# Start of a hybrid convolution / gating block: V's first weights as float32 with a VectorE cast, x of both tiles back to back, and the second tile's branch statistics summed on TensorE

**Profile.** The page is one execution under the profiler, slowest core; times in us unless marked ns, Lnnn a source line. Parts: engine busy times, 40 slices in busy tenths (PEclk is TensorE's granted clock), DMA queues, the critical chain, the costliest instruction groups (busy, mean ns, idle before and its releaser), DMA issues.

```text
span 1337.8 us, 19233 instructions; the slowest of 8 cores (1334.1 to 1337.8 us)
## 1 busy us (share of the span) xinstructions
PE 1317.7 (98%) x6559; PEld 608.6 (45%) x6559; DVE 790.3 (59%) x1347; ACT 514.7 (38%) x927; POOL 52.2 (4%) x64
## 2 busy tenths in 40 slices
PE   7999999999999999999999999999999999999997
PEld 5444444444444444444444444444444444444445
DVE  3689534535488845453657973644466785463356
ACT  4436411405464723040555461422336555121134
POOL 2000000000000000000000000000000000000000
PEclk9999999999999999999999999999999999999999
DMA  7954698444823479844590449976186056974003
GB/s 172 157 81 57 100 172 142 64 63 64 186 36 52 76 105 163 173 68 60 103 182 0 64 69 151 190 122 88 23 158 115 1 82 96 161 154 76 1 1 126
DMA packets 70959, 132.20 MB, mean 99 GB/s; under 512 B 2256, under 2 KB 22864, under 8 KB 70864
## 3 DMA queue, kind: packets, MB, share of 16 engines
q0 software_dynamic: 59328, 96.47, 49.1%
q1 hardware_dynamic: 11536, 34.50, 8.9%
HBM read 210.66 MB, written 16.78 MB: 170 GB/s over the span
## 4 chain that ended last, share of the span: by engine, by line
PE 92%; DMA 4%; DVE 1%; ACT 1%; issue 1%; DVEq 0%; POOL 0%; ACTq 0%; SPq 0%; POOLq 0%
PE PS L323 92%; DMA X<-xT 2%; DMA oT<-X 1%; DMA RING<-w_in 1%; ACT VH L537 0%; DVE HT L411 0%; ACT VH L534 0%; DVE ATY L399 0%; DVE X L399 0%; DVE X L794 0%; DVE ATY L473 0%; ACT VH L566 0%; DVE BNS L529 0%; DVE RL L719 0%; DVE BIAS L846 0%
## 5 line engine op out<-in xcount | busy, mean ns | idle before, releaser
L323 PE MATMUL PS<-HT,RING 128*128 128x512 bf16 x3072 | 678.4, 379 | 1.7 <-ACT VH L566 1.5
L323 PE MATMUL PS<-ATY,RING 128*128 128x512 bf16 (+2 forms) x2688 | 561.2, 369 | 3.9 <-DVE BIAS L846 2.6
L323 PEld LDWEIGHTS PS<-HT,RING 128*128 128x128 bf16 x3072 | 297.5, 98 | 359.6 <-issue 4.4
L323 PEld LDWEIGHTS PS<-ATY,RING 128*128 128x128 bf16 x2688 | 258.6, 98 | 300.6 <-issue 4.5
L687 DVE TENSOR_TENSOR X<-PS,X 128x512 f32<-128x512 f32 x312 | 213.6, 690 | 243.5 <-PE PS L323 242.1
L722 ACT ACTIVATE ATY<-RL 128x512 bf16<-128x512 f32 x256 | 160.8, 629 | 378.2 <-DVE RL L719 374.7
L719 DVE SCALAR_TENSOR_TENSOR RL<-PS,RSF 128x512 f32<-128x512 f32 x256 | 176.4, 690 | 189.9 <-PE PS L323 171.5
L390 DVE TENSOR_TENSOR SACC<-SACC,SQF 128x512 f32<-128x512 f32 x158 | 108.2, 685 | 11.8 <-ACT SQF L385 8.7
L385 ACT ACTIVATE SQF<-X 128x512 f32<-128x512 f32 x153 | 94.3, 624 | 39.3 <-DVE X L687 19.6
L407 ACT ACTIVATE HT<-X,PRM 128x512 bf16<-128x512 f32 x116 | 79.9, 715 | 66.7 <-DMA X<-xT 41.3
L385 ACT ACTIVATE SACC<-X 128x512 f32<-128x512 f32 x23 | 14.3, 620 | 172.6 <-PE PS L323 166.7
(11 more groups left out here) (96 smaller groups left out, 443.8 us busy)
## 6 DMA issues: line engine op xcount, KB each, us to landing
RING<-w_up POOLq DMA_DIRECT2D x16, 2048.0 KB, 17.9
RING<-w_down POOLq DMA_DIRECT2D x16, 2048.0 KB, 18.1
X<-xT SPq DMA_DIRECT2D x32, 512.0 KB, 9.7
oT<-X SPq DMA_DIRECT2D x28, 512.0 KB, 4.1
RING<-w_in POOLq DMA_DIRECT2D x9, 1024.0 KB, 17.2
RING<-w_out POOLq DMA_DIRECT2D x4, 2048.0 KB, 20.5
RING<-w_in POOLq DMA_DIRECT2D x3, 2048.0 KB, 17.3
RING<-w_in POOLq DMA_DIRECT2D x8, 512.0 KB, 18.0
```

The costliest lines, as they stand in the source:

```text
L323: ins = e.matmul(o, lhsT=l, rhs=r, start=st, stop=sp)
```

**Starting point.**

| | before |
|---|---|
| median of 3 runs | 1338.8 us |
| lowest | 1338.64 us |
| profiled execution, its own time | 1339.38 us |
| its span (slowest core) | 1337.8 us |
| spans of the 8 cores | 1334.1 to 1337.8 us |
| TensorE (PE) busy | 1317.7 us, 98% |
| VectorE (DVE) busy | 790.3 us, 59% |
| ScalarE (ACT) busy | 514.7 us, 38% |
| granted TensorE clock, mean of a core | 0.995 to 0.998 |
| chain that ended last | PE 92%, DMA 4%, DVE 1%, ACT 1%, issue 1% |

**Reference program.**

```python
def reference(x, norm1_g, w_in, conv_w, gmlp_ln_g, gmlp_ln_b, gmlp_ws, gmlp_bs,
              out_norm_conv_g, out_norm_gmlp_g, w_out, norm2_g, w_up, w_down, final_g):
    c = CONV_WIDTH                                         # 512
    h = rmsnorm(x, norm1_g[l])                             # x: (4, 8192, 1024) float32
    p = jnp.einsum('bsd,de->bse', h, w_in[l])              # 1024 -> 2560
    b_gate, c_gate, xc = p[..., 0:c], p[..., c:2*c], p[..., 2*c:3*c]
    u, v = p[..., 3*c:3*c + 512], p[..., 3*c + 512:]
    y_a = b_gate * causal_depthwise_conv(c_gate * xc, conv_w[l])   # width 3
    v = layernorm(v, gmlp_ln_g[l], gmlp_ln_b[l])
    y_b = u * spatial_gating(v, gmlp_ws[l], gmlp_bs[l])    # 128x128 mixing per head, chunk-causal, + bias
    y = jnp.concatenate([rmsnorm(y_a, out_norm_conv_g[l]),
                         rmsnorm(y_b, out_norm_gmlp_g[l])], axis=-1)
    x = x + jnp.einsum('bse,ed->bsd', y, w_out[l])
    h2 = rmsnorm(x, norm2_g[l])
    a = jax.nn.relu(jnp.einsum('bsd,df->bsf', h2, w_up[l]))        # 1024 -> 4096
    x = x + jnp.einsum('bsf,fd->bsd', a * a, w_down[l])
    return rmsnorm(x, final_g)
```

**Patch.** V's first weights have an input tensor of their own, laid out so that each partition reads its rows in one stretch. ScalarE issues four DMAs that bring them as float32 into the third x buffer, and VectorE casts them to bfloat16 in eight pieces. Before, GpSimd issued four casting DMAs. The x of tile 1 follows that of tile 0 on SyncE's queue (before: it waited for the third piece of V's weights); the halo columns come between them. The first weight quarter waits for the second piece of tile 1's x instead of the last. Twelve matmuls of the constant are put behind each of three steps of V's loop, and the 170 at the start become 120. In tile 1's V, three banks instead of two are worked on as data arrive. The halo's normalisation comes behind V of tile 0; the constants of the spatial gating come behind the second half of tile 0's convolution. For tile 1, `y_norm` (both branches) squares into `VH` in bfloat16 and sums with four matmuls, where VectorE added the float32 squares and one matmul summed. The host scheduler's estimate of DMA rates changes as well.

```diff
--- before.py
+++ after.py
@@ -103,7 +103,7 @@
                 if op.npred == 0:
                     ready[op.eng].append(op)
             t_free = {e: 0.0 for e in ENGS}
-            q_free = {"sp": 4.0, "pool": 8.0, "act": 4.0, "pe": 0.0, "dve": 0.0}
+            q_free = {"sp": 5.0, "pool": 8.0, "act": 5.0, "pe": 0.0, "dve": 0.0}
             seqs = {e: [o for o in ops if o.eng == e and o.seq] for e in ENGS}
             seq_at = {e: 0 for e in ENGS}
             order = []
@@ -133,7 +133,7 @@
                 if op.dma_key is not None:
                     t = max(q_free[op.eng], st + 2.0)
                     other = max(q_free[q] for q in ENGS if q != op.eng)
-                    left = op.nbytes / (225e3 if t < 24.0 else 295e3)
+                    left = op.nbytes / (320e3 if op.eng != "pool" else 295e3)
                     shared = max(0.0, min(other - t, 2.0 * left))
                     t += shared + left - shared / 2.0
                     q_free[op.eng] = t
@@ -237,6 +237,7 @@
     prm_d = nc.dram_tensor("prm", [128, NPRM], F32, kind="ExternalInput").ap()
     bsf_d = nc.dram_tensor("bsf", [128, 4, 128], F32, kind="ExternalInput").ap()
     wst_d = nc.dram_tensor("wst", [128, 8, 128], F32, kind="ExternalInput").ap()
+    wv = nc.dram_tensor("wv", [128, 8, 512], F32, kind="ExternalInput").ap()
     w_in = nc.dram_tensor("w_in", [D, 2560], F32, kind="ExternalInput").ap()
     w_out = nc.dram_tensor("w_out", [D, D], F32, kind="ExternalInput").ap()
     w_up = nc.dram_tensor("w_up", [D, 4096], F32, kind="ExternalInput").ap()
@@ -247,7 +248,7 @@
         return w.rearrange("(k p) n -> p k n", p=128)
 
     pieces = [None, (cut(w_in[:, 0:1024]), 1024), (cut(w_in[:, 1536:2048]), 512), (cut(w_out), 1024)]
-    wx, wv = cut(w_in[:, 1024:1536]), cut(w_in[:, 2048:2560])
+    wx = cut(w_in[:, 1024:1536])
     for p in range(4):
         pieces.append((cut(w_up[:, 1024 * p:1024 * (p + 1)]), 1024))
         pieces.append((cut(w_down[1024 * p:1024 * (p + 1), :]), 1024))
@@ -356,7 +357,7 @@
                 src = xT[m, :, 2 * MT * j:2 * MT * (j + 1)].rearrange("p (k t) -> p k t", k=2)
                 S.add("sp", lambda e, src=src, j=j: e.dma_start(out=X[xb][:, 2 * j:2 * j + 2, :], in_=src),
                       reads=list(reads), writes=[("X", xb, 2 * j), ("X", xb, 2 * j + 1)], dma_key=("xl", xb, j),
-                      nbytes=4 * 128 * 2 * MT)
+                      nbytes=4 * 128 * 2 * MT, seq=m < 2)
 
         def store_x(m, j, lo=0, hi=MT, tag=None):
             xb = m % 3
@@ -512,19 +513,21 @@
                 for k in range(8):
                     pe_group(banks, [(PS[banks[t]][:, :], HT[:, hm, k, t * 128:(t + 1) * 128], WV[:, k, 512:1024],
                                       k == 0, k == 7) for t in range(4)],
-                             reads=[("HT", hm, k), ("Wv", k // 2), ("Wq", 0, 2), ("Wq", 0, 3)])
+                             reads=[("HT", hm, k), ("Wv", k), ("Wq", 0, 2), ("Wq", 0, 3)])
+                    if k in (1, 3, 5):
+                        pe_group(6, [(PS[6][:, 0:128], ONESD[:, :], ONESD[:, :], True, True)] * 12, reads=[("const0",)])
             if m == 1:
                 for k in range(8):
-                    pe_group(banks[0:2], [(PS[banks[t]][:, :], HT[:, hm, k, t * 128:(t + 1) * 128], WV[:, k, 512:1024],
-                                           k == 0, k == 7) for t in range(2)],
-                             reads=[("HT", hm, k)] + [("Wv", q) for q in range(4)] + wk(0, (2, 3)))
+                    pe_group(banks[0:3], [(PS[banks[t]][:, :], HT[:, hm, k, t * 128:(t + 1) * 128], WV[:, k, 512:1024],
+                                           k == 0, k == 7) for t in range(3)],
+                             reads=[("HT", hm, k)] + [("Wv", q) for q in range(8)] + wk(0, (2, 3)))
             for u in range(2):
                 for t in (2 * u, 2 * u + 1):
                     bank = banks[t]
-                    if m > 1 or (m == 1 and u == 1):
+                    if m > 1 or (m == 1 and t == 3):
                         pe_group(bank, [(PS[bank][:, :], HT[:, hm, k, t * 128:(t + 1) * 128], WV[:, k, 512:1024],
                                          k == 0, k == 7) for k in range(8)],
-                                 reads=[("HT", hm, k) for k in range(8)] + [("Wv", q) for q in range(4)] + wk(0, (2, 3)))
+                                 reads=[("HT", hm, k) for k in range(8)] + [("Wv", q) for q in range(8)] + wk(0, (2, 3)))
                     if m < 2:
                         S.add("dve", lambda e, t=t, bank=bank: e.bn_stats(out=BNS[:, t, :], in_=PS[bank][:, :]),
                               reads=[("ps", bank)], writes=[("BNS", t)])
@@ -671,7 +674,15 @@
             mm_ = m % 2
             gbase, ebase = (GCONV, 0) if which == "a" else (GGM, 4)
             src, yk = ybuf(m, which)
-            sum_squares(src, yk, 4, ONESE)
+            if m == 1:
+                for c in range(4):
+                    S.add("act", lambda e, c=c: e.activation(out=VH[:, c, :], in_=src[:, c, :], func=AF.Square),
+                          reads=[yk[c]], writes=[("VH", c)])
+                for c in range(4):
+                    pe_group(SBANK, [(PS[SBANK][:, :], ONESE[:, :], VH[:, c, :], c == 0, c == 3)],
+                             reads=[("VH", c), ("const",)], seq=False, slack=0.4)
+            else:
+                sum_squares(src, yk, 4, ONESE)
             rs = nxt("rs", 2)
             S.add("dve", lambda e: e.scalar_tensor_tensor(
                 out=RS[rs][:, :], in0=MS[mm_][:, :], scalar=EPS, in1=PS[SBANK][:, :], op0=ALU.mult, op1=ALU.add),
@@ -800,15 +811,17 @@
 
         S.add("sp", lambda e: e.dma_start(out=PRM[:, :], in_=prm_d), writes=[("prm",)], dma_key=("misc", 0),
               nbytes=26624)
-        S.add("sp", lambda e: e.dma_start(out=XH, in_=xh), writes=[("YB", 0)], dma_key=("misc", 4), nbytes=131072)
         load_x(0)
+        S.add("sp", lambda e: e.dma_start(out=XH, in_=xh), writes=[("YB", 0)], dma_key=("misc", 4), nbytes=131072, seq=True)
         for kh in range(4):
-            S.add("pool", lambda e, kh=kh: e.dma_start(out=RING[0][:, 2 * kh:2 * kh + 2, 512:1024],
-                                                       in_=wv[:, 2 * kh:2 * kh + 2, :]),
-                  writes=[("Wv", kh)], dma_key=("cast", 0, 4 + kh), nbytes=4 * 128 * 1024, seq=True)
-        load_x(1, reads=[("Wv", 2)])
+            S.add("act", lambda e, kh=kh: e.dma_start(out=X[2][:, 2 * kh:2 * kh + 2, :], in_=wv[:, 2 * kh:2 * kh + 2, :]),
+                  writes=[("X", 2, 2 * kh), ("X", 2, 2 * kh + 1)], dma_key=("vl", kh), nbytes=4 * 128 * 1024)
+        for k in range(8):
+            S.add("dve", lambda e, k=k: e.tensor_copy(out=RING[0][:, k, 512:1024], in_=X[2][:, k, :]),
+                  reads=[("X", 2, k)], writes=[("Wv", k)], dur=0.45)
+        load_x(1)
         for (i, q) in ((0, 0), (1, 2), (1, 0), (0, 1), (1, 3), (1, 1), (2, 0), (2, 1)):
-            cast_quarter(i, q, [("X", 1, 3)] if (i, q) == (0, 0) else [])
+            cast_quarter(i, q, [("X", 1, 1)] if (i, q) == (0, 0) else [])
         WSF = [RSF[i][:, :].rearrange("p (h i) -> p h i", h=4) for i in range(2)]
         late = [("Wq", 0, 1)]
         S.add("sp", lambda e: e.dma_start(out=WSF[0], in_=wst_d[:, 0:4, :]), reads=late, writes=[("RSF", 0)],
@@ -848,21 +861,21 @@
                     in1=BIAS[:, c, :], op0=ALU.mult, op1=ALU.add),
                     reads=[("ps", SBANK), ("const",), ("BIAS",)], writes=[("BIAS",)], n=128)
 
-        pe_group(SBANK, [(PS[SBANK][:, 0:128], ONESD[:, :], ONESD[:, :], True, True)] * 170, reads=[("const0",)],
+        pe_group(SBANK, [(PS[SBANK][:, 0:128], ONESD[:, :], ONESD[:, :], True, True)] * 120, reads=[("const0",)],
                  seq=False)
         for g in range(NGRP):
             mA, mB = 2 * g, 2 * g + 1
             last = g == NGRP - 1
             if g == 0:
-                halo_norm()
                 norm1(mA, "dadadada", pe_sum=2)
                 stage1_v(mA)
+                halo_norm()
                 norm1(mB, "dddddddd", pe_sum=2)
                 stage1_v(mB)
                 conv(mA, (0, 1))
                 conv(mB, (0, 1))
+                conv(mA, (2, 3))
                 spatial_consts()
-                conv(mA, (2, 3))
                 y_norm(mA, "a")
                 stage1_su(mA)
                 y_norm(mA, "b")
@@ -984,6 +997,7 @@
         "prm": np.ascontiguousarray(prm),
         "bsf": np.ascontiguousarray(bsf),
         "wst": np.ascontiguousarray(wst),
+        "wv": np.ascontiguousarray(f(inp["w_in"][0])[:, 2048:2560].reshape(8, 128, 512).transpose(1, 0, 2)),
         "w_in": f(inp["w_in"][0]),
         "w_out": f(inp["w_out"][0]),
         "w_up": f(inp["w_up"][0]),
```

**Forecast.** TensorE, busy 98% of the span, was taken to set the end. The sum was 1338.8 - 8 (start) - 2.6 (BIAS) - 1.5 (second output projection's hole) + 1.3 (extra matmuls) = 1328.0 us, range 1322 to 1336.

**Outcome.** About level: a run takes 0.40% less time than it did.

| | before | after |
|---|---|---|
| median of 7 runs each | 1339.1 us | 1333.6 us |
| median of the fast ones | 1338.8 us | 1333.6 us |
| lowest | 1338.1 us | 1332.2 us |
| ratio after / before, fast runs | | 0.9960, 95% interval 0.9946 to 0.9974 |
| profiled execution, its own time | 1339.4 us | 1332.2 us |

The kernel became 0.4% faster, 5.2 us by these medians. The forecast was a gain of 10.8 us. The predicted 1328.0 us had a range from 1322 to 1336, so the time lies inside the range, but the gain is half of what the sum said. The two profiled executions differ by more, 7.2 us: the one of the kernel after was the fastest of its seven.

A forecast was written before the change was run, and what follows sets the result against it.

The forecast's parts named there:

- the dense stretch should begin at about 25.5 instead of 33.5: minus 8: Start of the kernel: earlier x of tile 1 lets TensorE's unbroken work begin earlier, worth 8 us.
- Three tile-sized transfers end near 24 us: Start: three float32 transfers of 2.1 MB at some 300 GB/s end near 24 us.
- The quarters: Weight quarters, about 4.8 us apart: begun near 20.5, they land at about 25, 30, 35 and 40, just before being read.
- The BIAS hole: Second halo product: TensorE waits 2.6 us on BIAS for the same bank; putting that product first gives minus 2.6.
- The hole before the second output projection: TensorE's 1.2 us wait for the normalised product: shrinks by perhaps 1.5; six more matmuls at 0.22 add 1.3.
- The slower side: Start: transfers slow each other, shorter warm-up leaves the clock low, quarters late; about 1342 us, no chance of its own given.

**Why the prediction was half right.**

**The main cause of the measured gain.** More than half of it is the moved constants. With them alone moved in the kernel before, the time fell from 1338.5 to 1335.6 us (ratio 0.9972, mean span of the cores 3.6 us less), where the whole change gave 5.2 us (ratio 0.9960). In the kernel before, the bank of the second halo product was held by the BIAS operations, TensorE stood for 2.65 us on every core, and then on the slowest core ran at a granted clock of 0.50 for about 2 us and a mean of 0.80 over 2 more. The rest is the new start: with the start put back alone, the constants and the sums kept, the kernel took 1334.6 us against 1333.6, and the mean span of the cores was 1.9 us longer.

**The step that failed: "the dense stretch should begin at about 25.5 instead of 33.5: minus 8".** The sum took the earlier begin of the stretch in which TensorE is busy without a break as 8 us of time, as if the same work were left in it. The new start brought 1 to 2 us. The begin itself came as forecast: on the slowest core the first V matmul of the stretch began at 25.65 us after, at 33.46 before. But the two stretches don't hold the same work. These are the V matmuls (RING,HT) and the sums of squares (ATY,ONESD) from there to the first convolution matmul, in the timeline of the kernel before and then of the kernel after:

```profile
33.46 0.59 PE L323 MATMUL PS<-RING,HT 128*128 128x512 bf16 x2 [0.25 <-DVE HT L411]
33.89 0.38 PE L323 MATMUL PS<-ATY,ONESD 128*128 128x512 bf16 x1
34.16 2.32 PE L323 MATMUL PS<-RING,HT 128*128 128x512 bf16 x10
36.31 0.38 PE L323 MATMUL PS<-ATY,ONESD 128*128 128x512 bf16 x1
36.53 1.89 PE L323 MATMUL PS<-RING,HT 128*128 128x512 bf16 x8
38.26 1.89 PE L323 MATMUL PS<-HT,RING 128*128 128x512 bf16 x8
```

```profile
25.65 3.19 PE L324 MATMUL PS<-RING,HT 128*128 128x512 bf16 x14
...
28.78 2.75 PE L324 MATMUL PS<-RING,HT 128*128 128x512 bf16 x12
31.36 0.35 PE L324 MATMUL PS<-ATY,ONESD 128*128 128x32 bf16 x8
31.78 1.24 PE L324 MATMUL PS<-RING,HT 128*128 128x512 bf16 x5
32.86 1.89 PE L324 MATMUL PS<-ATY,ONESD 128*128 128x512 bf16 x8
34.59 1.89 PE L324 MATMUL PS<-RING,HT 128*128 128x512 bf16 x8
36.31 3.62 PE L324 MATMUL PS<-HT,RING 128*128 128x512 bf16 x16
```

Before, 20 of the 64 V matmuls were left at 33.46 us; after, 40 at 25.65 us (39 in the records, one is missing). Twenty more at 0.216 us are 4.3 us, six more sums are 1.3, the halo's small ones 0.35: 5.9 of the 7.8 us are spent again at once, and the convolution starts only 1.95 us earlier on these slowest cores, 3.2 as a mean over all cores. Between its waits the kernel before had finished V of tile 0 and done 12 of tile 1's 32 matmuls, piece by piece as x came; at 25.65 us the kernel after still had 8 of tile 0 and all of tile 1 to do. The sum took that work as done in both.

The other cores say the same with other counts. As a mean of the eight, the last wait of TensorE before the convolution ends at 31.7 us before and 24.1 after, and the convolution starts 5.5 us behind it before, 9.9 behind it after: 4.4 of 7.7 us are spent again. A count of the work would have shown the limit. After, V's first matmul starts at 11.0 us (mean; 13.3 before), and the matmuls from there to the convolution, those of the constant left out, take 17.8 us without any wait. A convolution 8 us earlier, at 29.2 us, left no room for a wait; there are 2.6 us of them, and 2.6 us of the constant's matmuls in V's loop. One block of these stands in the way on the slowest core, from 24.77 to 25.44 us, when the last gain of tile 0 had been done since 23.89; no run left it out:

```profile
24.55 0.38 PE L324 MATMUL PS<-ATY,ONESD 128*128 128x512 bf16 x1 [0.49 <-ACT ATY L418]
24.77 0.83 PE L324 MATMUL PS<-ONESD 128*128 128x128 bf16 x12
25.44 0.38 PE L324 MATMUL PS<-ATY,ONESD 128*128 128x512 bf16 x1
```

**The transfers.** "Three tile-sized transfers end near 24 us" was wrong too, by 3 us: the last piece of tile 1's x landed at 26.9 us as a mean of the cores and at 28.5 on the slowest (before: 28.9 and 30.5). The rate behind it was read from a wrong end, 28.48 us, when half of that x had landed. And the first weight quarter was forecast to be asked for near 20.5 us; it waits for the first piece of tile 1's x only and was asked for at a mean of 23.6 (26.1 before). On the slowest core after, the gains of the first two pieces of that x, two each, still wait for them:

```profile
24.90 0.88 DVE L412 TENSOR_SCALAR HT<-X,PRM 128x512 bf16<-128x512 f32 x2 [1.23 <-DMA X<-xT]
26.14 0.91 DVE L412 TENSOR_SCALAR HT<-X,PRM 128x512 bf16<-128x512 f32 x2 [0.36 <-DMA X<-xT]
```

That the dense stretch began at 25.65 all the same is luck: TensorE still had tile 0's V to do while tile 1's x came in. Wrong was also the silent assumption that x of tile 0 comes as early as before. Its last gain went from 17.1 to 20.9 us. With x of tile 1 held back it was still at 20.1, and with V's weights by casting DMA at 16.9, so it is the float32 copy of V's weights, not x of tile 1, that delays it. And that copy is what the start lives on: with the casting DMA the last of V's weights lands at 26.5 us instead of 19.1, tile 0's last V matmul comes at 28.5 instead of 24.4, and the convolution starts at 37.5 us, as if the start had not been changed.

The DMA totals of the first 30 us (packets and MB by queue) show what the kinds carry, of the slowest core of the kernel before and then of the kernel after; q1 is x, q0 the casting queue, q10 ScalarE's:

```profile
q1 hardware_dynamic: 1439, 4.35, 53.4%
q0 software_dynamic: 1088, 1.05, 24.3%
```

```profile
q1 hardware_dynamic: 1440, 4.35, 50.4%
q10 hardware_dynamic: 576, 2.10, 24.0%
```

A packet of the casting queue lands 1.05 MB / 1088, about 1 KB; one of ScalarE's queue 3.6 KB; one of x 3.0 KB. The Trainium skill ("DMA: Bandwidth & Descriptors", Queues, rings and completion order) says that each DMA engine takes turns between the queues it has work for, packet by packet. If the packets that the profile counts are those of the page, which no run here shows, a queue of small packets would get the small share beside x, and one of large packets would take it from x; the landmarks agree with that in direction (x's last gain at 16.9 us and V's last matmul at 28.5 with the cast, 20.9 and 24.4 with the copy), but no run here changed the packets alone. Why the float32 copy is the faster one stays open.

**The quarters** were said to land just before they are read. After, one core of the eight (core 3) waited for one, 1.15 us near 40 us, and the others never did, so this held in the main, though they were asked for 3 us later than forecast. Not foreseen was the wait of about 1 us on the way from the convolution's start to the first halo product. On most cores it is for a bank that VectorE or ScalarE still reads: there the convolution catches up with them.

**The BIAS hole: "minus 2.6".** Right in its cause and its sign, too small: the stretch is 4.4 us shorter in the trace, and the time 2.9 us by the medians and 3.7 by the ratio, because the clock that fell in the hole was not priced.

**The hole before the second output projection: "minus 1.5, plus 1.3".** The pair was right in kind: with VectorE adding the squares as before the kernel took 1334.1 us, 0.6 more than after, and in the trace the stretch differs by 0.1 us. The hole itself was 1.2.

**The slower side** (transfers that slow each other until the start gains nothing, and a low clock after the shorter warm-up) did happen in part: the last gain of tile 0's x was done 3.8 us later. Against that, V's weights came earlier, the first piece at 8.3 us instead of 12.4. The clock was no worse: before and after, two cores of the eight ran a few microseconds of the start at 0.50.

Where the forecast's 10.8 us went, in terms of time: the start gave 1.0 (medians) to 1.9 (mean spans) instead of 8, the constants 2.9 to 3.7 instead of 2.6, the statistics 0 to 0.7, not told apart from 0, instead of 0.2.

**What to carry to other kernels.**

When a change lets the busy stretch of the bounding engine begin earlier, count the work that is left in it at both points; what the engine had done during the old wait has to be done again inside the new stretch. Price such a change at the first landmark with the same work on both sides, not where the idle time ends. A shared bank can be worth more than a whole reordering of loads: here one moved block of constants gave more than the new start (2.9 us against 1.0 by the medians, 3.6 against 1.9 by the mean spans), and a hole in TensorE costs its wait and the slow clock behind it. And before crediting a group of changes, hold back each one: here the eye-catching part, x of both tiles back to back, gave nothing (1332.3 us without it, 1333.6 with it).

**What the hardware showed beyond the expected.**

- A wait of 2.65 us on a TensorE that had been busy until then was followed, on the slowest core, by a granted clock of 0.50 in the 2 us after it and 0.80 in the next 2; sixteen matmuls took 4.59 us instead of 3.61. On all eight cores the mean clock from 66 to 75 us was 0.81 or 0.82. The Trainium skill ("TensorE: Matmul & The Clock Gate", What's actually happening) gives 1.2 and 2.4 GHz as the two states of this clock; the trace agrees with 0.50 and 1.00. The 0.80 is a mean over both: from 72 to 73 us it is 0.59, from 73 to 74 us 1.00.
- Beside two back-to-back tiles of x the last of four casting DMAs landed at 26.5 us and the last of four float32 copies at 19.1 (mean of the cores). TensorE waited 6.0 us for the casting DMAs on the slowest core; four float32 copies of twice the landed bytes on a second hardware queue, plus eight casts of 0.43 us on VectorE, had tile 0's V done 4.1 us earlier (mean of the cores).
- Requests for a further 2 MB of x, made 10 us earlier, moved tile 0's last gain by only 0.8 us (20.1 to 20.9), little more than two executions with the same start differ (20.9 and 21.4), and brought tile 1 no earlier (first gain at 22.9 held back, 23.5 back to back).
